# Eight gate units moved from the own-token stage into the recurrence's last slots

### What does this kernel compute?

```python
u = rms_norm(x, mix_norm[l])
proj = u @ w_in[l]
nsa_p, rwkv_p, gate_p = jnp.split(proj, [NSA_DIM, NSA_DIM + RWKV_MIX_DIM], axis=-1)
y_a = nsa_attention(...)
y_b = rwkv7_time_mix(...)          # a scan over all tokens
g_a, g_b = jnp.split(gate_p, N_BRANCHES, axis=-1)
merged = (jax.nn.sigmoid(g_a) * (y_a @ w_attn_branch[l])
          + jax.nn.sigmoid(g_b) * (y_b @ w_rwkv_branch[l]))
x = x + merged @ w_out[l]
h = rms_norm(x, ffn_norm[l])
x = x + jnp.square(jax.nn.relu(h @ w_ffn_up[l])) @ w_ffn_down[l]
```

### Which lines change?

The last eight units of the own-token stage (the gates of the RWKV branch) are no longer made there. GpSimd adds the high and low parts of the own tokens back to fp32 and keeps them in the place where those gates stood. The eight weight units are loaded during slots 0 to 4 into the places of the output stage's first units. In slots 7, 8 and 9 TensorE multiplies them as they are, without rounding and remainder, by 32 plain fp32 products of 128x256, put between the recurrence's own work. ScalarE then writes the tanh with the norm's factor as its scale. Ahead of the output stage 6 of its units are now loaded in slots 5 to 8, and 8 more as the gate products free their places in slots 8 and 9, 14 as before. In the output stage the products for the RWKV output gate (GATE) go behind unit 1 in place of ahead of unit 0, ScalarE and VectorE take unit 1 earlier, the first merge comes one unit earlier, and GpSimd takes the remainders of units 2 and 4.

```diff
+O_HALF_RT = O_SMALL + 40
...
+OWN_FIRST = 12
+
+
+def own_tokens(GATES):
+
+    return [GATES[:, 2 + a, :].rearrange("p (b n) -> p b n", n=OWN) for a in range(2)]
...
@@ -594,7 +603,8 @@
-    N_UNITS = 20
+    N_UNITS = OWN_FIRST
+    KEEP = own_tokens(GATES)
...
@@ -617,7 +627,7 @@
-                if u == 12:
+                if u == N_UNITS - 1:
...
@@ -639,7 +649,16 @@
-            gates(4)
+            gates(2)
+
+        @block.gpsimd
+        def _(pool):
+            s, turn = stream.slot(1)
+            pool.wait_ge(stream.split[s], turn + 1)
+            for a in range(2):
+                chunks = slice(4 * a, 4 * a + 4)
+                pool.tensor_tensor(KEEP[a], hi_of(U)[:, chunks, OWN_COLS].bitcast(F32), lo_of(U)[:, chunks, OWN_COLS].bitcast(F32),
+                                   ALU.add)
...
@@ -648,6 +667,7 @@
+            dve.tensor_scalar(A.at(O_HALF_RT, 1), RT, 0.5, None, ALU.mult)
...
@@ -817,7 +837,7 @@
-            act.activation(GATES, GATES, ACT.Tanh, scale=0.5)
+            act.activation(GATES[:, 0:2, :], GATES[:, 0:2, :], ACT.Tanh, scale=0.5)
...
-LAST_SLOTS = [("turned", 0), ("turned", 1), ("turned", 2), ("turned", 3), ("key", 0), ("key", 1), ("decay", 0), ("rate", 0),
-              ("key", 2), ("decay", 1), ("rate", 1), ("key", 3), ("decay", 2), ("rate", 2), ("decay", 3), ("rate", 3)]
+GATE_SLOTS = [("turned", 0), ("turned", 1), ("turned", 2), ("turned", 3), ("key", 0), ("key", 1), ("decay", 0), ("rate", 0)]
+GATE_LOADED_IN = [0, 0, 1, 1, 2, 3, 4, 4]
+LAST_SLOTS = [("key", 2), ("decay", 1), ("rate", 1), ("key", 3), ("decay", 2), ("rate", 2), *GATE_SLOTS, ("decay", 3), ("rate", 3)]
 LAST_AHEAD = 14
 PARTS = 4
-LAST_LOADED_IN = [0, 0, 1, 1, 2, 3, 4, 4, 5, 6, 6, 7, 8, 8]
...
+LAST_LOADED_IN = [5, 6, 6, 7, 8, 8]
+FIRST_AT = {"decay": 0, "rate": 4096, "key": 8192, "turned": 12 * 1024}
...
@@ -1218,9 +1240,15 @@
-    MEAN, VAR = (PS[:, b, 0:DONE * OWN].rearrange("p (j n) -> p j n", n=OWN) for b in (1, 2))
+    MEAN, VAR = (PS[:, 2, 0:DONE * OWN].rearrange("p (j n) -> p j n", n=OWN) for _ in range(2))
...
+    GATE_RAW = [WK.at(FIRST_AT[kind] + 1024 * j, 2, HALF) for kind, j in GATE_SLOTS]
+    GATE_UNITS = len(GATE_SLOTS)
+    KEEP = own_tokens(GATES)
+    GATE_OUT = [PS[:, b, :] for b in (1, 0)]
...
@@ -1253,24 +1281,34 @@
             wait, own_wait = waits(sp)
             for slot in SLOTS:
                 its = stages(slot)
-                units = [u for u in range(LAST_AHEAD) if LAST_LOADED_IN[u] == slot]
-                for u in units:
-                    kind, j = LAST_SLOTS[u]
+                gates = [g for g in range(GATE_UNITS) if GATE_LOADED_IN[g] == slot]
+                units = [u for u in range(len(LAST_LOADED_IN)) if LAST_LOADED_IN[u] == slot]
+                for kind, j in [GATE_SLOTS[g] for g in gates] + [LAST_SLOTS[u] for u in units]:
...
-                    if units:
+                    if gates or units:
                         wait(f"p_{'xz'[part % 2]}{n}", its[x])
+                    for g in gates:
+                        c, cols = part // 2, slice(HALF // 2 * (part % 2), HALF // 2 * (part % 2) + HALF // 2)
+                        w = w_own[OWN_FIRST + g].rearrange("p (c n) -> p c n", c=2)
+                        sp.dma_start(GATE_RAW[g][:, c, cols], w[:, c, cols]).then_inc(sem(f"own_in{g}"), 16)
                     for u in units:
                         last.load_part(sp, u, part)
+                    if slot == ITS:
+                        sp.wait_ge(sem("p_gate"), part + 1)
+                        last.load(sp, len(LAST_LOADED_IN) + part)
+                    if slot == ITS + 1:
+                        sp.wait_ge(sem("p_gate"), 4 + part + 1)
+                        last.load(sp, len(LAST_LOADED_IN) + 4 + part)
...
@@ -1325,6 +1363,12 @@
+                if slot == ITS + 1:
+                    act.wait_ge(sem("p_gate"), 6)
+                    act.activation(GATES[:, 2, :], GATE_OUT[0], ACT.Tanh, scale=A.at(O_HALF_RT, 1))
+                    act.wait_ge(sem("p_gate"), 8)
+                    act.activation(GATES[:, 3, :], GATE_OUT[1], ACT.Tanh, scale=A.at(O_HALF_RT, 1))
+                    act.activation(A.at(O_SMALL + 32, 1), cst(A, "eps"), ACT.Sqrt)
...
@@ -1856,6 +1900,22 @@
+            def gates(first_, end):
+
+                for x in range(first_, end):
+                    g, half, c = x // 16 * 4 + x % 8 // 2, x // 8 % 2, x % 2
+                    if x == 0:
+                        wait("z8", ITS - 1)
+                    if x == 16:
+                        wait("t32", ITS - 1)
+                    if c == 0 and half == 0:
+                        pe.wait_ge(sem(f"own_in{g}"), 16 * PARTS)
+                    cols = slice(HALF // 2 * half, HALF // 2 * half + HALF // 2)
+                    last_ = pe.matmul(GATE_OUT[g // 4][:, cols], KEEP[g % 4 // 2][:, 2 * (g % 2) + c, :], GATE_RAW[g][:, c, cols],
+                                      start=x % 8 == 0, stop=x % 8 == 7)
+                    if c == 1 and half == 1:
+                        last_.then_inc(sem("p_gate"), 1)
...
@@ -1870,20 +1930,30 @@
+                if slot == ITS + 1:
+                    gates(16, 22)
...
+                if slot == ITS:
+                    gates(4, 6)
...
+                if slot == ITS:
+                    gates(6, 8)
+                if slot == ITS + 1:
+                    gates(22, 26)
...
+                if slot == ITS + 1:
+                    gates(26, 27)
...
+                if slot == ITS + 1:
+                    gates(27, 28)
...
+                if slot == ITS:
+                    gates(8, 10)
+                if slot == ITS + 1:
+                    gates(28, 29)
...
+                if slot == ITS:
+                    gates(10, 11)
+                if slot == ITS + 1:
+                    gates(29, 30)
...
+                if slot == ITS - 1:
+                    gates(0, 2)
+                if slot == ITS:
+                    gates(11, 12)
+                if slot == ITS + 1:
+                    gates(30, 31)
...
+                if slot == ITS + 1:
+                    gates(31, 32)
...
+                if slot == ITS:
+                    gates(12, 13)
...
+                if slot == ITS - 1:
+                    gates(2, 4)
+                if slot == ITS:
+                    gates(13, 16)
...
@@ -2007,7 +2101,7 @@
-        put(last + 3, ("merge", n))
+        put(last + 3 if n else last + 2, ("merge", n))
...
+    put(1, ("gate", 0))
+    ON_POOL = (2, 4)
...
@@ -2062,6 +2158,11 @@
+                if kind == "gate":
+                    pe.wait_ge(g_loaded, 16)
+                    for j in range(PAIRS):
+                        last = pe.matmul(GATE[:, j], GUP[:, j * P:(j + 1) * P], GATE_IN, start=True, stop=True)
+                    last.then_inc(gate, 1)
...
-            pe.wait_ge(g_loaded, 16)
-            for j in range(PAIRS):
-                last = pe.matmul(GATE[:, j], GUP[:, j * P:(j + 1) * P], GATE_IN, start=True, stop=True)
-            last.then_inc(gate, 1)
...
@@ -2136,13 +2233,15 @@
 
             act.activation(SS[:, 0:1], cst(A, "eps"), ACT.Sqrt)
             act.activation(hi_of(Y)[:, 0:4, :], ATTN, ACT.Copy).then_inc(y_hi, 1)
+            stream.round(act, 0)
             act.wait_ge(centred, 1)
             act.activation(SQ[:, LAST], RWKV[:, LAST], ACT.Square).then_inc(squared, 1)
-            stream.round(act, 0)
+            stream.round(act, 1)
             act.wait_ge(var, 1)
             act.activation(ROOT[:, LAST], VAR, ACT.Sqrt, scale=1.0 / HD, bias=cst(A, "gneps")).then_inc(y_root, 1)
             for u in range(1, N_UNITS):
-                stream.round(act, u)
+                if u > 1:
+                    stream.round(act, u)
...
+            stream.rest(dve, 1)
...
-                stream.rest(dve, u)
+                if u > 1 and u not in ON_POOL:
+                    stream.rest(dve, u)
...
+
+        @block.gpsimd
+        def _(pool):
+            for u in ON_POOL:
+                stream.rest(pool, u)
```

More of the change, by code:

```diff
@@ L1067, in norm_places, with rwkv_chunks @@
     return first[:, 4:8, OWN_COLS], first[:, 4:8, OWN_AT - OWN:OWN_AT], *buffers
-LAST_SLOTS = [("turned", 0), ("turned", 1), ("turned", 2), ("turned", 3), ("key", 0), ("key", 1), ("decay", 0), ("rate", 0),
-              ("key", 2), ("decay", 1), ("rate", 1), ("key", 3), ("decay", 2), ("rate", 2), ("decay", 3), ("rate", 3)]
+GATE_SLOTS = [("turned", 0), ("turned", 1), ("turned", 2), ("turned", 3), ("key", 0), ("key", 1), ("decay", 0), ("rate", 0)]
+GATE_LOADED_IN = [0, 0, 1, 1, 2, 3, 4, 4]
+LAST_SLOTS = [("key", 2), ("decay", 1), ("rate", 1), ("key", 3), ("decay", 2), ("rate", 2), *GATE_SLOTS, ("decay", 3), ("rate", 3)]
 LAST_AHEAD = 14
 PARTS = 4
-LAST_LOADED_IN = [0, 0, 1, 1, 2, 3, 4, 4, 5, 6, 6, 7, 8, 8]
-def rwkv_chunks(nc, A, NV, WK, PS, RJ, LOW, LORA, SPREAD, R_PARTS, GATE_IN, last):
+LAST_LOADED_IN = [5, 6, 6, 7, 8, 8]
+FIRST_AT = {"decay": 0, "rate": 4096, "key": 8192, "turned": 12 * 1024}
```

(8 more changed lines are left out.)

### What did one profiled run look like?

One profiled execution on the slowest core, in us unless ns is written; L12 is line 12 of the kernel. 1 busy time (PEld: TensorE's weight loads), 2 busy tenths in 40 slices (PEclk: granted clock), 3 DMA queues, 4 the chain that ended last, 5 costly groups with the idle time before them and its releaser, 6 DMA issues. The chain is left out here.

```text
span 707.1 us, 16325 instructions; the slowest of 8 cores (693.9 to 707.1 us)
## 1 busy us (share of the span) xinstructions
PE 606.1 (86%) x7008; PEld 491.9 (70%) x7008; DVE 427.8 (61%) x663; ACT 302.0 (43%) x465; POOL 133.6 (19%) x108
## 2 busy tenths in 40 slices
PE   3999999998989696999857878788878578899997
PEld 2788788888976383677714767677767456678885
DVE  3761419658258533565376656655642469799995
ACT  5712110102237543434236445444531264687872
POOL 0121212316000201002052654544400000000000
PEclk9999999999999998999967799998995669999999
DMA  8431111013629360000000210111211069799970
GB/s 237 161 79 41 61 30 60 30 60 125 209 67 294 126 215 0 1 1 1 1 0 26 82 41 27 40 48 26 64 33 57 7 196 317 247 297 342 330 279 31
DMA packets 28583, 75.83 MB, mean 107 GB/s; under 512 B 3296, under 2 KB 11360, under 8 KB 28128
## 3 DMA queue, kind: packets, MB, share of 16 engines
q1 hardware_dynamic: 28368, 74.75, 33.4%
q10 hardware_dynamic: 144, 0.04, 0.0%
HBM read 73.21 MB, written 0.52 MB: 104 GB/s over the span
## 5 line engine op out<-in xcount | busy, mean ns | idle before, releaser
L331 PE MATMUL psum<-u,split 128*128 128x512 f32 (+1 forms) x248 | 93.2, 376 | 13.3 <-DVE u L386 11.3
L573 DVE TENSOR_TENSOR last_split<-kept,last_split 128x1024 fp32r<-128x1024 f32 x80 | 93.2, 1218 | 4.4 <-ACT last_split L568 4.4
L332 PE MATMUL psum<-u,split 128*128 128x512 f32 (+1 forms) x248 | 92.4, 372 | 0.0
L333 PE MATMUL psum<-u,split 128*128 128x512 f32 (+1 forms) x248 | 92.1, 371 | 0.0
L568 ACT ACTIVATE last_split<-kept 128x1024 fp32r<-128x1024 f32 x80 | 78.3, 1052 | 0.0
L277 ACT ACTIVATE split<-raw 128x1024 fp32r<-128x1024 f32 x16 | 17.0, 1060 | 116.5 <-PE psum L333 111.2
L262 POOL TENSOR_TENSOR split<-raw,split 128x1024 fp32r<-128x1024 f32 x16 | 40.3, 2524 | 131.8 <-ACT split L277 131.8
L331 PEld LDWEIGHTS psum<-u,split 128*128 128x128 f32 x248 | 47.3, 191 | 23.3 <-DVE u L386 11.5
L581 PE MATMUL psum<-last_split,own_split 128*128 128x512 f32 x144 | 58.4, 405 | 5.0 <-DVE own_split L2176 2.2
L583 PE MATMUL psum<-last_split,own_split 128*128 128x512 f32 x144 | 56.9, 395 | 0.0
L582 PE MATMUL psum<-last_split,own_split 128*128 128x512 f32 x144 | 56.9, 395 | 0.0
(11 more groups left out here) (313 smaller groups left out, 1328.6 us busy)
## 6 DMA issues: line engine op xcount, KB each, us to landing
kept<-w_last SPq DMA_DIRECT2D x66, 512.0 KB, 8.6
raw<-w_first SPq DMA_DIRECT2D x16, 512.0 KB, 3.5
kept<-w_last SPq DMA_DIRECT2D x56, 128.0 KB, 2.5
raw<-w_own SPq DMA_DIRECT2D x12, 512.0 KB, 6.4
tiles_rk<-x SPq DMA_DIRECT2D x8, 512.0 KB, 12.4
attn_tiles<-w_own SPq DMA_DIRECT2D x6, 512.0 KB, 6.8
kept<-w SPq DMA_DIRECT2D x2, 1024.0 KB, 6.9
attn_tiles<-w_tok SPq DMA_DIRECT2D x1, 1120.0 KB, 6.2
```

Source lines behind the costliest of these rows:

```text
L331: pe.matmul(out, W[:, s, 0, c, :], hi_of(U)[:, c, cols], start=c == 0, stop=False)
L332: pe.matmul(out, W[:, s, 0, c, :], lo_of(U)[:, c, cols], start=False, stop=False)
L333: last = pe.matmul(out, W[:, s, 1, c, :], hi_of(U)[:, c, cols], start=False, stop=c == KC - 1)
L573: dve.tensor_tensor(self.W[s][:, 1], self.raw[self.raw_slot(u)[0]], self.W[s][:, 0].bitcast(F32), ALU.subtract).then_inc(self.split[s], 1)
```

### How fast was the old version?

| | before |
|---|---|
| time, us (median of 3) | 706.47 |
| profiled execution, us | 708.85 |
| its span, slowest core (core 4), us | 707.1 |
| spans of the cores, us | 693.9 to 707.1 |
| mean granted TensorE clock of the cores | 0.924 to 0.942 |
| busy on core 4: PE, VectorE, ScalarE, GpSimd | 86%, 61%, 43%, 19% |
| HBM read | 73.21 MB, 104 GB/s over the span |

### What happened to the run time?

Run time went down by 1.0%.

The kernel after takes 697.66 us (median of 4 runs, 697.45 to 697.80). The ratio to the kernel before is 0.9899 (95% interval 0.9858 to 0.9940): about 1% faster, 7 us. In some executions the cores of one die were slower, at a lower clock; the ratios and the medians from here on leave these out. The profiled execution took 697.78 us, its slowest core (core 2) 696.0 us; for the kernel before these were 708.85 us and 707.1 us (core 4).

A forecast was written before the change was run, and what follows sets the result against it. The prediction took the own-token stage as bound by its stream of units, and the clock as deciding the cost in the last slots. It summed 706.5 - 14 + 7 - 4 to about 696 us, range 686 to 709 us.

The forecast's parts named there:

- The own-token stage: Own-token stage: bound by its stream of units; with 12 left it ends near 225.5 us, 14 us saved.
- The gate products in the slots: Last slots: 32 plain products take 17 us at full clock, some 6 into holes, some 4 back from recurrence: 7 added.
- The way to the full clock: Last slot: six products in a row bring the full clock, so a 256-column product takes 0.52 us, not 1.04.
- The strongest way to the other side: Last slots: clock stays at half, products add 33 less some 8 us of holes, 25 not 7; about 713 us.
- The output stage: Output stage: products not waiting for gate weights, earlier clock and two remainders fewer on VectorE save 4 us.
- three gains: Output stage: no wait for gate weights (1.41 us), clock up earlier, VectorE gives away two remainders (1.22 us each).

### Why was the prediction right in its direction, and where it was wrong?

The main cause of the 1%: the own-token stage lost eight units of loading, rounding, remainder and products, and fell from 37.96 to 25.56 us (mean of the cores, to the first product of the compression stage), while the same weights in the last slots (7 to 9) lengthened the recurrence by only 3.3 us, from 148.1 to 151.4. With the units left out of the kernel before altogether, the own-token stage fell by 13.7 us, the recurrence stayed at 148.0 us, and the ratio to before was 0.9822, against 0.9899 with the change. So the move brings somewhat over half of what doing no work for these gates would bring. These stretches are read from one execution of each kernel; the recurrence of kernels with the same recurrence code took from 151.4 to 153.3 us.

- **The own-token stage, forecast 14 us shorter.** The units were worth that: 13.7 us when left out. The change got 12.4. The missing 1.3 us may belong to a part the forecast gave no price: GpSimd (L660) adds high and low parts of the own tokens, and VectorE's remainders beside it are stretched. In the trace of after:

```profile
206.65 4.44 POOL L660 TENSOR_TENSOR tiles_rk<-u 128x512 f32<-128x512 f32 x2 [31.23 <-DVE split L574]
```

```profile
206.49 5.68 DVE L574 TENSOR_TENSOR split<-raw,split 128x1024 fp32r<-128x1024 f32 x3
212.10 2.35 DVE L574 TENSOR_TENSOR split<-attn_tiles,split 128x1024 fp32r<-128x1024 f32 x2
```

  Three remainders took 5.68 us beside GpSimd's adds, and two took 2.35 us just after them, which is 3.5 us for three. Whether this is the 1.3 us, or a part of it, was not tried by itself.

- **The gate products in the slots, forecast 17 us of products, 6 into idle time, 4 back by the clock: 7 us added.** The products did fill idle time and did raise the clock, but the net cost was 3.3 us and not 7. A plain 128x256 product took some 0.5 us at the full clock (eight records, four products, in 1.99 us), so 32 are 16 us. PE's idle time with a named releaser (that is, without the pauses marked "issue") fell from 8.1 to 1.8 us between slots 7 and 9, and from 3.7 to 0.6 us in slot 9: 9.4 us, not 6. The forecast had counted the wait ahead of L1785 and those of the scan steps, and not the other waits of slots 7 and 8. The recurrence grew by 3.3 us, which leaves 16 - 9.4 - 3.3, some 3 us, as an estimate of what the clock gave back (4 was forecast). The clock's mean over the cores rose from 0.55 to 1.00 in slot 9, and from 0.82 to 0.92 between slots 7 and 9. That this comes of the products is shown by a kernel with only 4 of the 32 issued: the clock was at 0.57 and 0.79 again, and the recurrence, with 28 fewer products, took 151.3 us all the same.

- **The way to the full clock, forecast through six products in a row in the last slot.** This step did not come about: on every core the clock was full by 520.1 us, and those six products start at 533.6 us or later. On core 5 of the kernel after it was already full at 507 us, ahead of the first gate product at 508.8 us, and on core 4 of the kernel before it was full from 552 to 558 us with no gate products at all. What differs is that with all 32 products it stayed full, on every core, past the last scan reading, and without them it fell again. Core 5 of the kernel after:

```profile
503.50:506.50 3.00, 3.00 (x72) 2.60 (x70) 1.29 (x5) 0.87 (x2) 0.00 (x0) 0.50 0.15 49
507.00:513.00 6.00, 5.35 (x163) 4.31 (x156) 2.21 (x9) 1.95 (x4) 0.00 (x0) 1.00 0.08 25
```

  The Trainium skill, TensorE: Matmul & The Clock Gate, section "What's actually happening", says that "the default state is throttled, and activity releases the throttle"; by that rule, core 2 of the kernel after agrees, with 0.50 at 510 to 516 us before its first gate products and 1.00 from 522 us on. How long PE is busy did not tell the clock by itself, though: with 4 of the 32 products it stayed at 0.50 with PE busy 5.66 and 5.76 of 6 us, and in the kernel before it was 1.00 with PE busy 2.24 of 6 us.

- **The strongest way to the other side, the clock at half through the last slots and 713 us.** It did not occur: every core of after was at full clock in slot 9. With each product issued twice the time was 711.35 us, at full clock, so the slots had room for one set of products and not for two.

- **The output stage, forecast 4 us shorter: this is the main step that failed.** It took 132.65 us against 132.03 before, and began 0.66 us later after the last scan reading. With the whole output stage put back, and the gate units still in the slots, the kernel took 697.48 us and the stage 131.70 us: the new order gained nothing. The forecast counted three gains, and each had slack or a price. First, the gate products no longer hold up unit 0, but they stand behind it and unit 1, and VectorE waits for them to finish the RWKV side: that side's last operation starts 8.6 us after the stage's first product (mean of the cores), where it started 6.3 us after it before. The last operation in the timelines of DVE, first of before (stage begun at 570.05 us, core 4), then of after (begun at 557.75 us, core 2):

```profile
575.93 0.69 DVE L2228 TENSOR_TENSOR tiles_rk<-tiles_rk,psum 128x512 f32<-128x512 f32 x1 [0.60 <-PE psum L2082]
```

```profile
566.53 0.69 DVE L2328 TENSOR_TENSOR tiles_rk<-tiles_rk,psum 128x512 f32<-128x512 f32 x1 [1.76 <-PE psum L2164]
```

  Second, the two remainders given to GpSimd free 2 x 1.22 us of VectorE, but take GpSimd 2.4 us each, and VectorE stands still beside them: one small operation took 1.69 us in place of 0.35 and ended 0.15 us after GpSimd did, and one remainder took 2.57 in place of 1.22. With only these two back on VectorE the stage was 0.65 us longer, so they were worth 0.65 us and not 2.4. Third, the clock was not up at the stage's start: after the last scan reading PE pauses for 2.33 us (core 2), the clock is at half again, and most of unit 0's products take 0.63 us each, as before.

- **The late start of the output stage, which the forecast gave no price.** The tanh of the last gates stands in slot 9, and behind it the square root's table is loaded again on ScalarE at 554.89 us (1.28 us), with an operation of 0.20 us behind it that ends at 556.38 us, past the last scan reading (555.08 + 0.33). The stage begins 2.56 us after that reading in place of 1.90. The kernel without gate work in the slots has 1.90 again. Whether it is the table load, as the trace suggests, or another part of the gate work was not tried alone.

- **The sum.** Forecast: 14 saved, 7 added, 4 saved, 696 us. By the stretches of one execution each: 12.4 saved, 0.8 saved in compression and attention, 3.3 added, 0.7 added, 0.6 added, which is 8.6 us; by the times it is 1.01%, 7 us. Two misses offset each other: the slots cost 4 us less than forecast, and the output stage gave 4 us and more less. That the time of 697.66 us lies close to the forecast is in part luck for that reason.

### What carries over to other kernels?

Work that a stage bound by loads and splitting cannot hide can go as plain fp32 products into a latency-bound stretch, one in which TensorE and VectorE mostly wait for each other's results. In this kernel the first 16 us of such products cost 3.3 us, since they filled idle time and kept the clock up for everything around them. Measure how much fits: the second 16 us cost 12.3. Before giving VectorE's work to GpSimd, see whether VectorE reads two SBUF operands at that time, and whether VectorE was the bound or only waited for something else a little later.

### What did the runs show of the hardware that was not expected?

- Beside a GpSimd operation that reads SBUF, a VectorE operation with two SBUF inputs (the small operation L2321 and the remainder L574 of the kernel after) ended only after GpSimd had: L2321 ran from 562.70 to 564.39 us, GpSimd from 561.87 to 564.24. The reciprocal with one input (L2319) overlapped the same GpSimd operation from 561.87 to 562.67 us, and neither was stretched (0.95 us, as without GpSimd beside it, and 2.37 us). The Trainium skill, SBUF — State Buffer, section "Who interferes with whom", says that a VectorE instruction with two SBUF inputs contends with a GpSimd instruction that reads SBUF, and of the port pair they share that "it's an exclusive lock"; by that rule, the trace agrees.
- Leaving 28 of the 32 gate products out gave no time at all (151.3 against 151.4 us of recurrence), because the idle time that they had filled came back (from 2.3 to 10.2 us from slot 7 to the last scan reading) and the clock fell.
- PE pauses with the releaser "issue" of up to 1.5 us move with the program, here across the start of slot 7, and can look like a gain or a loss of a stretch: slots 5 to 7 took 40.0 us before and 38.1 with the eight units left out, slots 7 to 9 took 34.9 and 37.0, with nothing changed in either. What they are was not looked into.
